# A decoder trunk step with the two stick-breaking stages run inside the projection

### Which function is being tuned?

```python
h = rmsnorm(x, norm_mix) @ w_in          # branch A (RWKV-7), B (stick-breaking), C (dilated), gates
...
def stick_breaking(q, k_all, v_all, q_idx, bias):
    z = jnp.einsum('bqhd,bkhd->bhqk', q, k_all) * (HEAD_DIM ** -0.5)
    z = z + bias[None, :, None, None]
    before = k_idx[None, :] < q_idx[:, None]
    log_keep = jnp.where(before, jax.nn.log_sigmoid(-z), 0.0)
    log_between = lax.cumsum(log_keep, axis=3, reverse=True) - log_keep
    att = jnp.where(before, jnp.exp(jax.nn.log_sigmoid(z) + log_between), 0.0)
    return jnp.einsum('bhqk,bkhd->bqhd', att, v_all)
```

### What was edited?

The two stick-breaking stages are gone as stages. Their work is eight iterations inside the projection, three steps apart, from step 17 on. Iteration k takes prompt block 7 - k together with four cached pages, one of each quarter of the cache (page 8i + 7 - k of quarter i), and iteration 0 also the new positions. Scores of both go to PSUM banks 3 and 4, side by side. The running sums of the keeps, which VectorE added in SBUF before, stay in banks 5 and 6: each iteration adds a product with the triangle and, once the sum is read, one with its complement. The values are accumulated in bank 7, a part for each quarter, and the quarters are joined at the end by factors exp(-sum). The projection's units keep three banks, 0 to 2. Gathers of four pages are issued by GpSimd among its weight work, into three buffers that lie in space of the RWKV tensors. `ORDER` has two tiles of branch C ahead of those of branch A, and the preparation of the pairs starts after the last iteration: at steps 48, 61 and 74 of 90, where it was 36, 49 and 62. The tails of those tensors are cleared after the last iteration.

The diff, cut to its core; `b_prompt`, `b_sample` and `stage_stick_breaking` are removed in it.

```diff
@@ -263,8 +263,6 @@
                     with semaphores(g):
                         stage_project(g)
                     with semaphores(g):
-                        stage_stick_breaking(g)
-                    with semaphores(g):
                         stage_dilated(g)
...
-ORDER = [13, 14, 15, 16, 11, 12, 9, 3, 6, 0, 4, 7, 1, 5, 8, 2, 22, 10, 25, 17, 21, 18, 24, 19, 20, 23]
+ORDER = [13, 14, 15, 11, 16, 12, 22, 25, 9, 3, 6, 0, 4, 7, 1, 5, 8, 2, 10, 17, 21, 18, 24, 19, 20, 23]
...
+STICK_AT = first_step(FINAL[ORDER.index(B_Q + 1)] + 1) + 1
+STICK_EVERY, NT = 3, SEQ // P
+SCORE, TRI, REST, VALUE = 0, 2, 3, 4
+STICK_END = STICK_AT + STICK_EVERY * (NT - 1) + VALUE + 1
 PREP = 9
 PREP_AT = []
 for _p in range(PAIRS):
-    PREP_AT.append(max(MIX_AT[A_V + _p] + 1, MIX_AT[A_R + _p] - 3, *([PREP_AT[-1] + PREP] if _p else [])))
+    PREP_AT.append(max(STICK_END + 1, MIX_AT[A_V + _p] + 1, MIX_AT[A_R + _p] - 3, *([PREP_AT[-1] + PREP] if _p else [])))
 NSTEP = max(len(STEPS) + 1, PREP_AT[-1] + PREP)
 made = lambda v, h: v + 1 if v < LANDED else LANDED + 2 * (v - LANDED) + h + 1
-bank_of = lambda v: v % 6
+UNIT_BANKS = 3
+bank_of = lambda v: v if v <= LANDED else (v - LANDED - 1) % UNIT_BANKS
+NWIN = HALO + MINE
+NPG = 4
+PB = 2 * NWIN + 2 * SBH * NQ
+PX = 2 * PB
+PN = SBH * NQ
+OW = NWIN + (NPG + 1) * NQ
...
+        at_x = (0, PX + PN, 2 * PX + PN)
+        sx = lambda k, n=PX: g.room_all[:, at_x[k % 3]:at_x[k % 3] + n]
+        sl = lambda k, n=PX: wide[:, 2 * NPG * 512:2 * NPG * 512 + n] if k % 2 else g.room_all[:, 3 * PX + PN:3 * PX + PN + n]
+        last_v = g.room_all[:, 4 * PX + 2 * PN:4 * PX + 2 * PN + 2 * P]
+        bias = wide[:, 2 * NPG * 512 + PX:2 * NPG * 512 + 2 * PX]
+        pages = lambda k: (wide[:, 0:NPG * 512], wide[:, NPG * 512:2 * NPG * 512], under[:, 0:NPG * 512])[k % 3].rearrange("p (s n) -> p s n", n=512)
+        vt = lambda b: last_v.rearrange("p (k n) -> p k n", k=2) if b == NT - 1 else g.bkv[:, 2:4, b * P:(b + 1) * P]
...
+                def gather(k):
+                    if k < 3:
+                        eng.wait_ge(s["ln"], 3)
+                    else:
+                        eng.wait_ge(sk["pv"], k - 2)
+                    for i in reversed(range(NPG)):
+                        n = 8 * i + 7 - k
+                        eng.indirect_dma_start(pages(k)[:, i, :], None, a["pool"],
+                                               bass.IndirectOffsetOnAxis(ap=rows[:, n:n + 1], axis=0)).then_inc(s_pg[k % 3], 16)
+                eng.wait_ge(sk["idx"], 1)
+                eng.wait_ge(s["sqa"], 6)
+                eng.wait_ge(s["odd"], 5)
+                eng.memset(sx(0, PX + PN)[:, PX:PX + PN], 0.0).then_inc(sk["z0"], 1)
+                done = 8
+                for v in range(LANDED, NUNIT):
+                    n = UNITS[v][0]
+                    for h in range(2):
+                        if v == FINAL[n] and n + 2 < NTILE and n >= 2:
+                            weights(HALF_NO[n + 2, h])
+                            done += 1
+                        if (v, h) not in STEP_OF:
+                            continue
+                        i = STEP_OF[v, h]
+                        if i in (3, 5, 7):
+                            gather((i - 3) // 2)
+                        k = stick(i, VALUE + 1)
+                        if k is not None and k + 3 < NT:
+                            gather(k + 3)
+                        if i == STICK_END + 1:
+                            eng.wait_ge(sk["ob"], 2)
+                            for t in (g.k, g.v, g.avt):
+                                eng.memset(t[:, :, T:TA], 0.0).then_inc(s["z"], 1)
+                            eng.memset(g.r[:, :, T - R0:NR], 0.0).then_inc(s["z"], 1)
+                assert done == 2 * NTILE
...
+                def scores(k):
+                    b = NT - 1 - k
+                    if k:
+                        eng.wait_ge(sk["x"], k)
+                    else:
+                        eng.wait_ge(sk["ta"], 2)
+                        eng.wait_ge(sk["tv"], 2)
+                        eng.wait_ge(sk["q"], 2)
+                    for h in range(SBH):
+                        at = slice(HD * (h % 2), HD * (h % 2) + HD)
+                        nc.tensor.matmul(g.ps[:, 3 + h % 2, h // 2 * NWIN:(h // 2 + 1) * NWIN], g.bkv[at, h // 2, b * P:(b + 1) * P],
+                                         g.bq[at, h // 2, 0:NWIN], start=True, stop=True)
+                    if k == 0:
+                        for p in range(2):
+                            nc.tensor.matmul(g.ps[0:NQ, 3, PB + p * 2 * NQ:PB + (p + 1) * 2 * NQ], g.bkv[:, p, SEQ:T], qz[:, p, :],
+                                             start=True, stop=True)
+                    eng.wait_ge(s_pg[k % 3], 16 * NPG * (k // 3 + 1))
+                    for i in range(NPG):
+                        for p in range(2):
+                            c0 = 2 * NWIN + i % 2 * PN + p * 2 * NQ
+                            mm = nc.tensor.matmul(g.ps[:, 3 + i // 2, c0:c0 + 2 * NQ], pages(k)[:, i, p * P:(p + 1) * P], qz[:, p, :],
+                                                  start=True, stop=True)
+                    mm.then_inc(sk["z"], 1)
+
+                def sums(k):
+                    eng.wait_ge(sk["sp"], k + 1)
+                    if k == 0:
+                        eng.wait_ge(sk["tv"], 3)
+                        eng.wait_ge(s["inv"], 3)
+                    for q in range(2):
+                        mm = nc.tensor.matmul(g.ps[:, 5 + q, 0:PB], g.tri, sl(k)[:, q * PB:(q + 1) * PB], start=(k == 0), stop=False,
+                                              skip_group_check=True)
+                    if k == 0:
+                        mm = nc.tensor.matmul(g.ps[:, 5, PB:PB + PN], g.tri, sl(0, PX + PN)[:, PX:PX + PN], start=False, stop=False,
+                                              skip_group_check=True)
+                    mm.then_inc(sk["sum"], 1)
+
+                def rest(k):
+                    eng.wait_ge(sk["arg"], k + 1)
+                    if k == 0:
+                        eng.wait_ge(sk["bl"], 1)
+                    c0 = 0 if k < NT - 1 else 2 * NWIN
+                    for q in range(2):
+                        mm = nc.tensor.matmul(g.ps[:, 5 + q, c0:PB], below, sl(k)[:, q * PB + c0:(q + 1) * PB], start=False, stop=(k == NT - 1),
+                                              skip_group_check=True)
+                    if k == 0:
+                        mm = nc.tensor.matmul(g.ps[:, 5, PB:PB + PN], below, sl(0, PX + PN)[:, PX:PX + PN], start=False, stop=False,
+                                              skip_group_check=True)
+                    mm.then_inc(sk["cm"], 1)
+
+                def values(k):
+                    eng.wait_ge(sk["am"] if k < 2 else sk["at"], k + 1)
+                    b = NT - 1 - k
+                    if k == 0:
+                        eng.wait_ge(s["inv"], 3)
+                    for h in range(SBH):
+                        p, e = h // 2, h % 2
+                        at = HALVES[e][1]
+                        nc.tensor.matmul(g.ps[at, 7, p * OW:p * OW + NWIN], vt(b)[:, p, e * HD:(e + 1) * HD],
+                                         sx(k)[:, e * PB + p * NWIN:e * PB + (p + 1) * NWIN], start=(k == 0 and p == 0), stop=(k == NT - 1),
+                                         skip_group_check=True)
+                    for i in range(NPG):
+                        for h in range(SBH):
+                            p, e = h // 2, h % 2
+                            c0 = i // 2 * PB + 2 * NWIN + i % 2 * PN + h * NQ
+                            mm = nc.tensor.matmul(g.ps[HALVES[e][1], 7, p * OW + NWIN + i * NQ:p * OW + NWIN + (i + 1) * NQ],
+                                                  pages(k)[:, i, 2 * P + h * HD:2 * P + (h + 1) * HD], sx(k)[:, c0:c0 + NQ],
+                                                  start=False, stop=(k == NT - 1), skip_group_check=True)
+                    if k == 0:
+                        for h in range(SBH):
+                            p, e = h // 2, h % 2
+                            mm = nc.tensor.matmul(g.ps[HALVES[e][1], 7, p * OW + NWIN + NPG * NQ:(p + 1) * OW], vn[:, h * HD:(h + 1) * HD],
+                                                  sx(0, PX + PN)[0:NQ, PX + h * NQ:PX + (h + 1) * NQ], start=False, stop=False,
+                                                  skip_group_check=True)
+                    mm.then_inc(sk["pv"], 1)
+
                 def side(i):
+                    if i in (STICK_AT - 2, STICK_AT - 1):
+                        turns(2 * (i - STICK_AT + 2))
+                        turns(2 * (i - STICK_AT + 2) + 1)
+                    for what, part in ((REST, rest), (TRI, sums), (VALUE, values), (SCORE, scores)):
+                        k = stick(i, what)
+                        if k is not None:
+                            part(k)
...
+                def keeps(k):
+                    n = PX + PN if k == 0 else PX
```

(175 more changed lines are left out.)

302 lines of the change are left out of this document (11 added, 291 removed).

### What does the profiler show before the change?

One profiled execution on the slowest core, in us unless ns is written; L12 is line 12 of the kernel. 1 busy time (PEld: TensorE's weight loads), 2 busy tenths in 40 slices (PEclk: granted clock), 3 DMA queues, 4 the chain that ended last, 5 costly groups with the idle time before them and its releaser, 6 DMA issues. The chain is left out here.

```text
span 867.0 us, 18645 instructions; the slowest of 8 cores (831.3 to 867.0 us)
## 1 busy us (share of the span) xinstructions
PE 706.8 (82%) x8071; PEld 640.1 (74%) x8071; DVE 334.4 (39%) x837; ACT 241.3 (28%) x471; POOL 164.0 (19%) x249
## 2 busy tenths in 40 slices
PE   4999998796995057955377499999999579999996
PEld 4899978594994036922245489999989479999995
DVE  4722138292923034031144235444443251455501
ACT  5513244445423023020121223222322203233201
POOL 5524213131444710000000100000000000344200
PEclk9999999698995569558668799999999889999998
DMA  9314111010224720002800622212442074888750
GB/s 250 111 38 110 41 58 49 25 37 25 72 63 138 210 68 2 0 1 68 234 1 1 235 79 73 91 46 92 138 135 88 32 231 160 274 278 274 256 163 26
DMA packets 36058, 92.60 MB, mean 107 GB/s; under 512 B 5044, under 2 KB 12724, under 8 KB 35800
## 3 DMA queue, kind: packets, MB, share of 16 engines
q1 hardware_dynamic: 32088, 80.74, 29.2%
q0 software_dynamic: 2560, 8.39, 3.5%
q10 hardware_dynamic: 1328, 2.27, 1.0%
HBM read 89.84 MB, written 4.28 MB: 109 GB/s over the span
## 5 line engine op out<-in xcount | busy, mean ns | idle before, releaser
L180 PE MATMUL ps<-pj_xl,pj_wh 128*128 128x344 f32 (+7 forms) x432 | 140.1, 324 | 15.8 <-DVE pj_xl L684 14.6
L181 PE MATMUL ps<-pj_xh,pj_wh 128*128 128x344 f32 (+7 forms) x432 | 136.8, 317 | 0.0
L182 PE MATMUL ps<-pj_xh,pj_wl 128*128 128x344 f32 (+7 forms) x432 | 136.6, 316 | 0.0
L174 POOL TENSOR_TENSOR pj_wl<-pj_wt,pj_wh 128x512 fp32r<-128x512 f32 x52 | 75.9, 1469 | 158.0 <-ACT pj_wh L573 157.7
L180 PEld LDWEIGHTS ps<-pj_xl,pj_wh 128*128 128x128 f32 x432 | 83.9, 194 | 23.0 <-issue 22.2
L181 PEld LDWEIGHTS ps<-pj_xh,pj_wh 128*128 128x128 f32 x432 | 83.9, 194 | 0.7 <-issue 0.5
L182 PEld LDWEIGHTS ps<-pj_xh,pj_wl 128*128 128x128 f32 x432 | 83.9, 194 | 0.0
L2011 PE MATMUL ps<-de_n,de_wt 128*128 128x138 f32 x704 | 83.2, 280 | 0.0
L2011 PEld LDWEIGHTS ps<-de_n,de_wt 128*128 128x128 f32 x704 | 83.1, 189 | 0.0
L1647 PE MATMUL ps<-dl_xg,wo 128*128 128x138 f32 x384 | 58.1, 293 | 0.0
L573 ACT CAST pj_wh<-pj_wt 128x512 fp32r<-128x512 f32 x52 | 31.6, 619 | 85.1 <-PE ps L182 77.2
(11 more groups left out here) (324 smaller groups left out, 1181.1 us busy)
## 6 DMA issues: line engine op xcount, KB each, us to landing
de_wt<-in_w_up SPq DMA_DIRECT2D x44, 512.0 KB, 5.3
pj_wt<-in_w_in SPq DMA_DIRECT2D x52, 256.0 KB, 3.0
wo<-in_w_in SPq DMA_DIRECT2D x24, 512.0 KB, 4.3
de_wt<-in_w_down SPq DMA_DIRECT2D x16, 512.0 KB, 4.7
wo<-in_w_out SPq DMA_DIRECT2D x8, 512.0 KB, 3.6
avt<-in_xT SPq DMA_DIRECT2D x6, 516.0 KB, 10.4
wb<-in_wbr SPq DMA_DIRECT2D x4, 768.0 KB, 9.9
de_wt<-in_w_down SPq DMA_DIRECT2D x8, 384.0 KB, 4.3
```

The costliest lines, as they stand in the source:

```text
L174: return eng.tensor_tensor(dst.bitcast(F32R), x, xh, ALU.subtract)
L180: nc.tensor.matmul(out, wh, xl, start=start, stop=False)
L181: nc.tensor.matmul(out, wh, xh, start=False, stop=False)
L182: return nc.tensor.matmul(out, wl, xh, start=False, stop=stop)
```

### How fast was the old version?

| what | value |
|---|---|
| time, median of 3 runs | 878.4 us (875.25 to 883.94) |
| profiled execution, slowest core | span 867.0 us (cores 831.3 to 867.0 us) |
| granted TensorE clock, mean of each die | 0.895 and 0.895 |
| TensorE busy over the span | 706.8 us, 82% |
| VectorE, ScalarE, GpSimd busy over the span | 334.4, 241.3, 164.0 us |
| last matmul of the projection issued | 258.80 us |
| first transfer of the dilated stage issued | 404.88 us |
| page gathers on GpSimd | 32, 31.2 us busy, 0.98 us each |

### What was expected?

The stick-breaking stretch was taken to lie wholly on the path that sets the end, and TensorE to fill the projection. Removing 142 us, adding 73 and 12, gains 57 us: 821 us predicted, range 800 to 850.

### Did it help?

Run time went down by 6.4%.

| | before | changed |
|---|---|---|
| median | 876.8 us (872.5 to 883.9, 4 runs) | 819.1 us (814.7 to 822.8, 4 runs) |
| profiled execution, slowest core | span 867.0 us | span 820.7 us |
| cores of the profiled execution | 831.3 to 867.0 us | 797.0 to 820.7 us |

The ratio is 0.936, 95% interval 0.926 to 0.947: 57.8 us less. The prediction was 821 us, between 800 and 850.

The account below looks back on a forecast made before the run.

Parts of the forecast that it names:

- The removed term: Stick-breaking stretch between projection and dilated stage: the change takes it away, about 142 us if 4 us of closing work stay.
- The reason given for its length: Stick-breaking stretch: long because 32 gathers are issued one after another and VectorE stands 23.7 us with nothing visible to wait for.
- The added term, 73 us of products: Projection: moved matmuls lengthen it nearly in full, 8.7 us per iteration, 70 us in eight, and 3 for the transposes.
- The allowance of 12 us: Projection: 12 us added for three PSUM banks, later preparation of the third pair, gathers among weight loads and semaphore hand-overs.
- The sum: Whole kernel: stretch removed less products and allowance, 142 - 73 - 12 = 57 us gained.
- The way to a slower kernel: Projection: gathers stall engines 40 us, banks and late preparation expose 40 more, a little clock lost: about 890 us; slower 0.02.

### Why was the prediction right?

**The main cause.** The kernel is 57.8 us faster because a stretch of its own, 143 us long on the slower die and 120 on the other, is gone from behind the projection but for 5 us, while the projection grew by 81 us. In the profiles the slowest core's dilated stage starts at 343.4 us instead of 404.9, 61.5 us earlier, and by the mean of the slower die 56.8 us earlier; the stages from there on were not changed. The moved work is about the same: TensorE was busy 90.5 of 147.5 us in the old stretch at a granted clock of 0.65, and does the same job now inside a stream in which it is busy 101.7 of 103 us at 1.00. The iterations were also written anew, with blocks and pages together and the running sums in PSUM; what that would have saved with the stages left where they were was not tried.

**The removed term.** The prediction took away 142 us, the slowest core's stretch without 4 us of closing work. On that core the stretch was 146.1 us, and 4.9 are left in the changed kernel, so 141 went; by the mean of its die 138 went, of the other die 115. The term is right because the time is that of the slowest core.

**The reason given for its length,** that 32 gathers hold up VectorE, failed for the greater part. The gathers, issued one after another while VectorE and ScalarE stood still for 21 us, looked like the cause. With 28 of the 32 gathers left out, the stretch was still 114.5 us by the mean of the cores (112 to 118) and the kernel only 16 us faster. The gathers explain 29 us on one die and 6 on the other; the rest was the stages' own work at a clock of about 0.7, and their chains of passes and products with nothing beside them. Hiding gathers alone would have given less than a third of the gain. Why TensorE, VectorE and ScalarE stood still on one die until the gathers ended, while the other die worked on under the same traffic, was not found out.

**The added term, 73 us of products,** was too large. By starts, an iteration's products take 6.1 us, not 8.7: 1.80 instead of 2.6 us for the page scores and about 1.0 instead of 2.4 for the page values; sums (2.14 against 2.4) and prompt scores (0.65 against 0.7) were close. The prediction had 8.7 and so 70 us in eight, and 3 for the transposes. The page scores had been sized from rows in which the clock was not full (0.62 of it from 341 to 351 us) and which had 32 moving columns, not 16, and the page values at the 0.075 us of products with 130 moving columns, where those with 8 take 0.031. Eight iterations are 49 us. The projection grew by 80.8 us by the mean of the cores; less the 18.2 us of the next point that leaves 62.6 for everything moved in, so 14 us are left. The trace shows most of them: in each iteration the three steps of the projection take 0.5 us more than undisturbed, 4 us in eight; the transposes take 1.8; and TensorE waits 3.4 us before the first product of the preparation, which the kernel before with only the side effects does not have. The rest, some 5 us, lies in the first iteration's extra products and hand-overs, which no run separated. That these products lie on the path at full price was right: with most page products left out, 18 us of them by starts, the projection ended 16 us earlier.

**The allowance of 12 us** for three banks, late preparation, gathers among the weight loads and hand-overs was too small. In the kernel before, with just the new order, the late preparation and three banks put in, the projection ended 18.2 us later and the kernel went from 883.7 to 906.9 us. It had been sized by the wait that the preparation cost already. The new waits are of another kind: finished units sit in three banks while their evictions stand behind the preparation's passes in VectorE's program, 7.5 to 8.6 us each time, three times. With six banks after the last iteration these waits vanish, the projection ends 12 us earlier, and the kernel was 10.4 us faster beside the changed one.

**The sum,** 142 - 73 - 12 = 57 us, met the measured 57.8 us partly by luck, by two errors that cancelled: 85 us were added in the prediction, 81 in the measurement, split 73 and 12 against 63 and 18. On another chip the same change gave only 48 us.

**The way to a slower kernel,** which the prediction put at about 890 us, did not happen. It needed gathers that stall the engines inside the projection for 40 us and 40 us more for banks and lateness. Issued four at a time, with the pages wanted an iteration or more later, they left TensorE busy throughout; of the 80 us that this way asked for, the 18 of order, banks and lateness came.

### What carries over to other kernels?

A short stage with small products and long chains behind a barrier is worth what its stretch lasts on the slowest core, and costs, moved into a stage that TensorE already fills, somewhat more than the sum of its products from start to start at the full clock (63 us here, 49 of them such products); take that distance from rows of the same shape and clock. Look then at what is borrowed for it: PSUM banks taken from the host stage turn a delayed eviction on VectorE into a wait of TensorE, and they can be given back as soon as the guest is done. When an engine stands still beside a transfer in one trace, look at the cores of the other die before calling the transfer the cause.

### What did the runs show of the hardware?

VectorE and GpSimd slow each other where both read two operands from SBUF. In the changed kernel VectorE's passes of 1032 columns took 1.23 us (319.24 and 321.70) before GpSimd's four splits of weights got going and 2.2 to 2.3 us beside them, and the splits took 8.14 us for four against 1.30 us for one alone. The Trainium skill, "SBUF — State Buffer", section "Who interferes with whom", says that these two engines share a pair of ports under an exclusive lock. The trace agrees in that both are slowed; no run here shows the lock itself. Three such passes stood in front of the eviction that TensorE waited 8.6 us for: at 1.23 us each it would have started some 3 us earlier, an estimate.

The trace has two matmul instructions for each of these fp32 products. Of the page scores, with 128 weight columns for 16 moving ones, one came every 0.112 us (16 in 1.80), and of the page values, with 64 weight columns for 8 moving ones, every 0.031 us (32 in 0.98), both at the full clock. The Trainium skill, "TensorE: Matmul & The Clock Gate", section "LDWEIGHTS (loading the stationary operand)", gives a weight load as its columns divided by 1.2 in ns, an estimate of 107 and 53 ns. The first agrees; the second is beaten by the measurement, which decides. The value products alternate between the two halves of the output partitions, and whether that lets them overlap was not tried.

The same two stages with the same gathers held one die for 143 us and the other for 120, in one run die 0 and in another die 1. With an eighth of the gather traffic all cores took 112 to 118 us. While the slower die stood still, from 289 to 307 us, its slowest core moved 213 GB/s, and a core of the die that worked on 206. From 289 to 308 us the four cores of the slower die landed no packet of their instruction queues, and those of the other die one or two each; whether that is the cause was not tested.
